# The router of the last token tile worked out ahead of its LayerNorm, and another unit of expert weights in the one-time slot

### What does this kernel compute?

```
h = _layer_norm(DEEPNORM_ALPHA * x + mix, ln1_g, ln1_b)      # (x - mu) * rsqrt(var + eps) * g + b
logits = (h @ w_router).astype(f32) + b_router
top_v, top_i = lax.top_k(logits, TOP_K)
gate_w = jax.nn.softmax(top_v, axis=-1)
...                                                          # tokens gathered by expert
    hh = xblk @ w_gu[e] + b_gu[e]                            # 1024 -> 2048
    act = (up + 1.0) * (gate * jax.nn.sigmoid(GLU_ALPHA * gate))
    return act @ w_down[e] + b_down[e]                       # 1024 -> 1024
...
y = _layer_norm(DEEPNORM_ALPHA * h + f, ln2_g, ln2_b)
```

### What does the change do?

For tile 1 the router product is taken on x ahead of the LayerNorm. With G = gain * W, logits = rstd * (x @ G - mu * colsum(G)) + colsum(bias * W) + b_router. The folded weights and their column sums are made once (a new product `fold`). x is transposed in four blocks of 256 columns, each as soon as its output projection is added, and the product accumulates over the blocks. VectorE does `route` in the middle of the LayerNorm of tile 1. The gather of tile 1 takes the normed rows in float32 as they are (8 products) where it took two fp32r parts (16 products); the parts are made later, for the other gathers. The count of tokens moves behind the first up unit. Fillers go from 12 to 7. The one-time slot holds unit 8 of the 192 (counted from 0) in place of unit 0, and unit 0 lies in the first of the eight slots; units from 9 on keep their slots.

```diff
-            + [("ht", 2, 0), ("ht", 2, 1), ("lg", 2), ("out", 0, 1), ("ht", 0, 0), ("ht", 0, 1), ("out", 1, 1), ("rk", 2)]
-            + [("lg", 0), ("out", 2, 1), ("rk", 0), ("out", 3, 1), ("ht", 1, 0), ("ht", 1, 1), ("lg", 1)]
+            + [("fold",), ("ht", 2, 0), ("ht", 2, 1), ("lg", 2), ("out", 0, 1), ("ht", 0, 0), ("ht", 0, 1), ("out", 1, 1)]
+            + [("rk", 2), ("lg", 0), ("xb", 0), ("out", 2, 1), ("rk", 0), ("xb", 1), ("out", 3, 1), ("xb", 2), ("lg", 1), ("xb", 3)]
...
-EARLY = 1
+LONE = 8
...
         def place(n):
-            return n - EARLY if n < EARLY else (n - EARLY) % SLOTS
+            return -1 if n == LONE else (n - (n > LONE)) % SLOTS
...
             def next_unit(n, m=None):
-                was_up, e, j = unit_at(n - SLOTS)
+                was_up, e, j = unit_at(n - SLOTS - (n - SLOTS <= LONE))
...
+            def turn_block(j):
+                pe.wait_ge(freed(("out", j, 1)), NO[("out", j, 1)] // 8 + 1)
+                o = claim(("xb", j))
+                for c in range(2):
+                    f0 = j * 256 + c * 128
+                    last = nc.tensor.transpose(o[:, c * 128:(c + 1) * 128], xr[:, 1, f0:f0 + 128], ident)
+                last.then_inc(full(("xb", j))[0], 1)
+
+            def router_block(j):
+                pe.wait_ge(xb_ready, j + 1)
+                for c in range(2 * j, 2 * j + 2):
+                    last = mm(bank(("lg", 1))[:, 0:NE], ot[:, c, 128:256], wr_gain[:, c, :], start=c == 0, stop=c == KC - 1)
+                return last
...
             router(0, 4)
+            turn_block(0)
             tokens_times("out", 2, 1, ga)
             ranks(0, 3)
+            turn_block(1)
             tokens_times("out", 3, 1, ga)
+            turn_block(2)
+            claim(("lg", 1))
+            router_block(0)
+            router_block(1)
...
-            for half in range(2):
-                first_gather(ORDER[:2], half, True)
+            turn_block(3)
+            first_gather(ORDER[:2], range(0, 2))
+            router_block(2)
+            router_block(3).then_inc(full(("lg", 1))[0], 1)
+            first_gather(ORDER[:2], range(2, 4))
+            released(7)
+            first_gather(ORDER[:2], range(4, 8))
+            ranks(1, 4)
             spare = claim(("gwt",))
-            keep_clock(2)
-            turn_h(1, 5)
-            keep_clock(2)
-            router(1, 6)
-            keep_clock(6)
-            ranks(1, 4)
...
-            keep_clock(2)
+            keep_clock(5)
...
-            pe.wait_ge(onehot_ready, 1)
-            pe.wait_ge(parts_ready, 3)
-            for half in range(2):
-                first_gather(ORDER[2:], half, False).then_inc(gathered, 1)
+            pe.wait_ge(oh1_ready, 1)
+            pe.wait_ge(h_ready, 5)
+            last_gather(0)
+            last_gather(1)
+            keep_clock(2)
             released(0)
             released(1)
-            expert_up(units(True, 0), 0, gathers=1)
+            expert_up(units(True, 0), 0, gathers=1, between=[count_tokens], after=(0,))
...
-                link(centred(xr[:, t, :], hrow[:, t, :], 128, t + 2, ln1[0], rstd))
-                scaled(hrow[:, t, :], 128, rstd, ln1[1], h_ready)
-                split_h(t + 1, t)
+                if t == 0:
...
+            dve.wait_ge(ln_step, normed[0])
+            V.bn_aggr(mv, st6).then_inc(var_ready, 1)
+            dve.wait_ge(var_ready, 3)
+            V.scalar_tensor_tensor(hrow[:, 1, 0:512], xr[:, 1, 0:512], mv[:, 0:1], ln1[0][:, 0:512], ALU.subtract, ALU.mult)
+            dve.wait_ge(std_ready, 3)
+            link(V.reciprocal(rstd, rstd))
             route(2, 1)
-            first_onehot(1).then_inc(onehot_ready, 1)
+            link(V.scalar_tensor_tensor(hrow[:, 1, 512:], xr[:, 1, 512:], mv[:, 0:1], ln1[0][:, 512:], ALU.subtract, ALU.mult))
+            for half in range(2):
+                part = hrow[:, 1, half * 512:(half + 1) * 512]
+                last = V.scalar_tensor_tensor(part, part, rstd, ln1[1][:, half * 512:(half + 1) * 512], ALU.mult, ALU.add)
+            last.then_inc(h_ready, 1)
+            dve.wait_ge(*full(("rk", 1)))
...
+                last = V.tensor_scalar(oh1[:, e * CAP:(e + 1) * CAP], cst("iota64"), rank[:, 1, e:e + 1], None, ALU.is_equal)
+            last.then_inc(oh1_ready, 1)
...
             link(last)
 
+            split_h(2, 1)
+
             dve.wait_ge(soft4_ready, 3)
```

More of the change, by code:

```diff
@@ L144 @@
 WRT = GA2 + 640
+OH1 = WRT + 256
+FOLD = BB + 1088
 SP = 17408
@@ L152 @@
 COLS = BGU + 512
-BR = COLS + 32
+BR = COLS + 42
 PACKED = BR + NE - CONST
@@ L156 @@
 MISC = DEC + 48
-ARENA = MISC + 64
-EARLY = 1
+ARENA = MISC + 48
+LONE = 8
 Y = 0
@@ L277, in build @@
         wrt = reg(WRT, 256, KC)
+        wr_gain = reg(FOLD, 256, KC)
+        wr_bias = reg(QE, 256, KC)
+        wr_sums = reg(FOLD + 256, 2 * NE, 2)
+        wr_rows = reg(FOLD + 320, 2 * NE, 2)
+        oh1 = reg(OH1, 128)
         pool_out_p = ar[0:PBUF, SP + 1024:SP + 1536]
@@ L281, in build @@
         ln2 = (reg(LN2, D), reg(LN2 + D, D))
-        LN2_FREE = (NE - 1) * UP_UNITS + 1 + EARLY
+        LN2_FREE = (NE - 1) * UP_UNITS + 2
         LATER_AT = SLOTS - EXP_UNITS
@@ L292, in build @@
         bgu = reg(BGU, 512, 16)
-        cols = reg(COLS, 26)
+        cols = reg(COLS, 42)
         dec = reg(DEC, 48, HEADS)
@@ L427, in build @@
         onehot_ready = sem("onehot_ready")
+        fold_ready = sem("fold_ready")
+        fold_done = sem("fold_done")
+        xb_ready = sem("xb_ready")
+        oh1_ready = sem("oh1_ready")
         parts_step = sem("parts_step")
@@ L524, in landed @@
         def landed(n, m=None):
-            if n < EARLY:
+            if n == LONE:
                 return alone_in, 16
             s = POSITIONS[place(n)]
-            value = 16 * (MIX_FILLS[s] + (n - EARLY) // SLOTS + 1)
+            value = 16 * (MIX_FILLS[s] + (n - (n > LONE)) // SLOTS + 1)
             return filled[s], value if m is None else m * (16 * PERIOD * EXP_UNITS // SLOTS) + value
@@ L534, in landed_later @@
             s = POSITIONS[pos]
-            return filled[s], b * 16 + 16 * (MIX_FILLS[s] + len(range(pos, NE * EXP_UNITS - EARLY, SLOTS)) + 1)
+            return filled[s], b * 16 + 16 * (MIX_FILLS[s] + len(range(pos, NE * EXP_UNITS - 1, SLOTS)) + 1)
         def by_chunk(view, t):
@@ L565, in _ @@
                     sp.wait_ge(*full(("v", 3, 2)))
-                    sp.dma_start(slot_view(-1), w_gu[0, 0, :, :]).then_inc(alone_in, 16)
+                    is_up, e, j = unit_at(LONE)
+                    sp.dma_start(slot_view(-1), (w_gu if is_up else w_down)[e, j, :, :]).then_inc(alone_in, 16)
             def load_unit(is_up, e, j, pos, halves=False):
@@ L596, in _ @@
                     sp.wait_ge(*full(FREE_AFTER[i]))
-                load_unit(*unit_at(i + EARLY), i)
-            first = UNIT_SEQ[(True, 3, 0)]
-            for n in range(SLOTS + EARLY, first):
+                load_unit(*unit_at(i), i)
+            first = LONE + SLOTS + 1
+            for n in range(SLOTS + 1, first):
                 next_unit(n)
@@ L924, in released, with first_gather, last_gather @@
                 pe.wait_ge(bank_free[n], LAST_USE[n])
-            def first_gather(tiles, half, first):
-                for c in range(4 * half, 4 * half + 4):
+            def first_gather(tiles, chunks):
+                for c in chunks:
                     for t in tiles:
                         for a in range(2):
[L931 to L934, removed]
+                            mm(ex[6 + c // 4][:, (c % 4) * 128:(c % 4 + 1) * 128], h_parts[a][t][:, c * 128:(c + 1) * 128],
+                               onehot[:, 0, t, :], start=t == tiles[0] and a == 0 and c % 4 == 0,
+                               stop=False, skip_group_check=True)
+            def last_gather(half):
+                for c in range(4 * half, 4 * half + 4):
+                    last = mm(ex[6 + half][:, (c % 4) * 128:(c % 4 + 1) * 128], hrow[:, 1, c * 128:(c + 1) * 128], oh1,
+                              start=False, stop=True, skip_group_check=True)
+                last.then_inc(gathered, 1)
             def keep_clock(n):
@@ L946, in _ @@
                 tokens_times("out", j, 0, ga)
+            pe.wait_ge(fold_ready, 1)
+            o = claim(("fold",))
+            mm(o[:, 0:2 * NE], cst("ones"), wr_sums.rearrange("p a e -> p (a e)"), start=True, stop=True)\
+                .then_inc(full(("fold",))[0], 1)
             turn_h(2, 1)
@@ L953, in _ @@
             router(0, 4)
+            turn_block(0)
             tokens_times("out", 2, 1, ga)
             ranks(0, 3)
+            turn_block(1)
             tokens_times("out", 3, 1, ga)
+            turn_block(2)
+            claim(("lg", 1))
+            router_block(0)
+            router_block(1)
             released(6)
-            released(7)
             pe.wait_ge(rows_zero, 1)
@@ L961, in _, with count_tokens @@
             pe.wait_ge(parts_ready, 2)
-            for half in range(2):
```

(77 more changed lines are left out.)

### What did one profiled run look like?

The page is one execution under the profiler, slowest core; times in us unless marked ns, Lnnn a source line. Parts: engine busy times, 40 slices in busy tenths (PEclk is TensorE's granted clock), DMA queues, the critical chain, the costliest instruction groups (busy, mean ns, idle before and its releaser), DMA issues.

```text
span 1261.1 us, 15516 instructions
## 1 busy us (share of the span) xinstructions
PE 1153.9 (91%) x6233; PEld 635.4 (50%) x6233; DVE 469.0 (37%) x801; ACT 248.9 (20%) x408; POOL 27.5 (2%) x44
## 2 busy tenths in 40 slices
PE   6999999999999999998898899989888988898884
PEld 6999999988543433433343233324233423343331
DVE  4576565665632233322222131322222222322135
ACT  4553444410211111101110111111111101110112
POOL 0000110200000000000000000000000000000001
PEclk9999999999999999999999999999999999999998
DMA  9536544782599999999999999999999999999993
GB/s 378 212 107 233 169 162 146 253 351 82 221 428 424 427 426 427 427 428 428 428 428 427 429 427 429 428 429 427 428 428 429 428 427 429 428 428 428 426 426 131
DMA packets 37945, 454.50 MB, mean 360 GB/s; under 512 B 4461, under 2 KB 4589, under 8 KB 9096
## 3 DMA queue, kind: packets, MB, share of 16 engines
q1 hardware_dynamic: 33744, 439.62, 83.6%
q0 software_dynamic: 4160, 14.29, 3.3%
HBM read 447.70 MB, written 6.31 MB: 360 GB/s over the span
## 4 chain that ended last, share of the span: by engine, by line
DMA 51%; PE 42%; DVE 4%; ACT 1%; issue 1%; SPq 0%; DVEq 0%; ACTq 0%
DMA ring<-in_w_gu 31%; DMA ring<-in_w_down 20%; PE bank L1024 12%; PE bank L713 12%; PE bank L1052 6%; PE bank L756 2%; PE bank L997 1%; PE bank L789 1%; PE bank L1076 1%; PE bank L848 1%; PE bank L835 1%; DMA ring<-in_w_mix 1%; PE bank L768 1%; PE bank L838 1%; DVE arena L1654 1%
## 5 line engine op out<-in xcount | busy, mean ns | idle before, releaser
L1024 PE MATMUL bank<-ring,arena 128*64 128x512 f32 x1504 | 338.4, 597 | 44.6 <-DMA ring<-in_w_gu 44.6
L1024 PEld LDWEIGHTS bank<-ring,arena 128*64 128x64 f32 x1504 | 103.5, 137 | 258.1 <-issue 180.5
L1052 PE MATMUL bank<-ring,arena 128*64 128x512 f32 x784 | 178.7, 598 | 18.1 <-DMA ring<-in_w_down 17.8
L713 PE MATMUL bank<-arena_r,ring_r 128*128 128x320 f32 x848 | 182.3, 316 | 0.0
L1893 DVE SCALAR_TENSOR_TENSOR arena_r<-bank,arena,arena_r 64x512 fp32r<-64x512 f32 x62 | 46.5, 749 | 289.9 <-ACT arena_r L1425 289.5
L713 PEld LDWEIGHTS bank<-arena_r,ring_r 128*128 128x128 f32 x848 | 138.8, 188 | 0.6 <-issue 0.4
L1856 DVE COPY arena<-bank 128x512 f32<-128x512 f32 x32 | 22.1, 692 | 290.0 <-PE bank L1024 290.0
L1024 PE MATMUL bank<-arena 128*64 128x512 f32 x528 | 119.9, 597 | 7.9 <-DMA arena<-in_w_gu 7.7
L1052 PEld LDWEIGHTS bank<-ring,arena 128*64 128x64 f32 x784 | 54.1, 137 | 122.0 <-issue 99.3
L1413 ACT ACTIVATE arena<-bank 128x512 f32<-128x512 f32 x32 | 19.1, 598 | 420.3 <-PE bank L1024 420.3
L1516 DVE TENSOR_TENSOR ring_r<-ring,ring_r 128x1024 fp32r<-128x1024 f32 x56 | 67.7, 1223 | 55.4 <-ACT ring_r L1240 55.2
(11 more groups left out here) (263 smaller groups left out, 935.0 us busy)
## 6 DMA issues: line engine op xcount, KB each, us to landing
ring<-in_w_gu SPq DMA_DIRECT2D x94, 2048.0 KB, 35.0
ring<-in_w_down SPq DMA_DIRECT2D x48, 2048.0 KB, 35.2
arena<-in_w_gu SPq DMA_DIRECT2D x33, 2048.0 KB, 35.3
ring<-in_w_mix SPq DMA_DIRECT2D x32, 1024.0 KB, 5.1
arena<-in_w_down SPq DMA_DIRECT2D x15, 2048.0 KB, 35.0
arena<-in_state_gla POOLq DMA_DIRECT2D x4, 1024.0 KB, 7.0
out<-arena POOLq DMA_DIRECT2D x4, 1024.0 KB, 5.3
alone<-in_w_gu SPq DMA_DIRECT2D x1, 2048.0 KB, 9.5
```

Of the source, the lines that this page charges most:

```text
L713: last = mm(o[:, 0:NT], w[a][:, c, f0:f0 + 128], rhs[b][:, c, :], start=c == 0 and a + b == 0, stop=c == chunks - 1 and a == 1)
L1024: last = mm(ex[i][side * CAP:(side + 1) * CAP, :], xgt[:, 2 * j + c, block * CAP:(block + 1) * CAP], w[:, c, i * D + side * 512:i * D + (s ...
L1052: last = mm(out[side * CAP:(side + 1) * CAP, :], actt[:, 4 * j + c, :], w[:, c, side * 512:(side + 1) * 512], start=j == 0 and c == 0, sto ...
```

### What were the times without the change?

| | before |
|---|---|
| median of 3 runs, us | 1263.88 (1263.73 to 1265.6) |
| profiled execution, us | 1262.74 |
| its span, us | 1261.1 |
| granted TensorE clock, mean | 0.995 |
| TensorE busy | 1153.9 us, 91% |
| VectorE busy | 469.0 us, 37% |
| ScalarE busy | 248.9 us, 20% |
| chain that ended last | DMA 51%, PE 42%, DVE 4% |
| DMA in 12 us, 286 to 298 us | 0 to 4 GB/s |
| DMA from 340 us on | 423 to 434 GB/s in most windows |

### What was expected?

Reading expert weights was taken to bound the kernel from the second expert on. An experts' start 3.0 us earlier plus 0.6 us left of the slot gave 3.6 us, so 1260.3 us, range 1257.6 to 1262.4.

### Did it help?

About level: a run takes 0.22% less time than it did.

| | before | after |
|---|---|---|
| median of 13 runs each, us | 1263.73 (1262.37 to 1265.79) | 1260.4 (1260.01 to 1262.93) |
| ratio after / before | | 0.9978, 95% interval 0.997 to 0.9986 |
| profiled execution, us | 1262.74 | 1262.93 |
| its span, us | 1261.1 | 1261.3 |
| TensorE busy, us | 1153.9 | 1156.6 |

What follows compares the result with a forecast made beforehand.

Steps and rivals of the forecast that it cites:

- the stream of weights: Expert weight loads: a 2.1 MB unit takes 4.9 us, an up unit on TensorE 3.5; their start and holes set the time.
- the 3.5 us that the slot brings: First refill waits for the first unit (3.6 us after the experts' start), not the second (7.1 us): 3.5 us earlier.
- a hole: Tenth load of the stream waits for unit 10, third expert's first up unit; about 2.9 us lost, 0.6 us of slot stays.
- from the second expert on: From the second expert to the end, reading expert weights was claimed to bound the kernel, at 4.9 us per unit.
- The start of the experts: From the output projection to the first up product: start at about 323.5 instead of 326.52, 3.0 us earlier.
- added transposes: On TensorE, they move the output projection's end from 312.55 to about 313.2.
- The one-hots: On VectorE after the top four (1.9 us) and half passes of 0.7 us: forecast to be ready at 321.6.
- the gather and two fillers: On TensorE before the first up product: float32 gather of 8 products and two fillers, 1.6 us, behind fillers ending at 321.9.
- VectorE's slack: Before VectorE's first copy of an expert: 6.08 us of slack, which takes the deferred split of 1.9 us.
- The slower outcome: VectorE work behind the rank stalls the first experts, some 5 us: 1265.5 us; a slower time had chance 0.05.
- faster by over 0.2%: Whole kernel's time against the kernel before: faster by over 0.2% given 0.76, within 0.2% given 0.19.

Runs made afterwards that it cites:

- the whole change: The changed kernel, with a slot's weight read out of PSUM over all 128 partitions; 1260.77 us, ratio 0.9973 to the kernel before.
- the router's part alone: The changed kernel with the one-time slot holding unit 0 again, units from 1 on as before; 1260.98 us, ratio 0.9981 to the kernel before.
- The slot alone: The kernel before with unit 8 in the one-time slot and unit 0 in the first of eight, router as before; 1262.13 us, ratio 0.9989.
- the edit to the slot's weight: On the changed kernel, weight read from PSUM over all 128 partitions into its own column, not over 64; 1260.77 us.

### Why was the prediction right?

The forecast was 1260.3 us, and 1260.4 us was measured. It rested on three claims: the time follows the stream of weights; the experts start earlier by 3.0 us; of the 3.5 us that the slot brings, a hole takes all but 0.6 us. The first held for the end of the kernel, though not from the second expert on as it was put, and the third held. The second was 0.9 us too large. Where "distances" are named below, they are times in the profile counted from the start of the samples' output projection, which the change does not touch.

**The main cause of the outcome.** Counted from the start of the samples' output projection, the first refill is issued 5.5 us earlier than before (2.1 us since the experts start earlier, 3.4 us since unit 0 gives its slot free in place of unit 1), but the last weights are only 2.4 us earlier. Most of the missing 3.1 us is a hole in the stream: its tenth load waits until TensorE has used the first up unit of the third expert, which lies behind a gather of 5.4 us for the next pair of experts, and from 376 to 380 us only 131 to 168 GB/s flow where it was 422 before. With another unit in the one-time slot (unit 12 for unit 8, nothing else altered) the stretch ran at 434 GB/s and the kernel took 1257.4 us, against 1260.77 us for the whole change: the whole lead of the stream then reached the end. The gain of the change is so the router's part, 1.6 us by the distances when it was run alone, and 0.8 us of the slot.

**That the stream bounds the end.** Right for the end. With the router's part alone the first refill came 1.6 us earlier and the last products of TensorE 1.6 us earlier. But "from the second expert on" is too early: in the kernel before TensorE waits for a load for the first time at 544.5 us, and until then it works on units that landed earlier. This does not touch the sum, since the stream itself runs at 427 to 428 GB/s from 400 to 1200 us, so a late start or a hole stays in it until TensorE has caught up.

**The hole.** Right, and of the size forecast. The forecast was 2.9 us. By the traffic from 370 to 385 us, 3.3 us are missing in the whole change and 0.4 us already in the kernel before, so 2.9 us more. Closing it gave back 3.1 us at the last products and 3.4 us in the medians, though only 1.9 us at a product in the middle of the stream, which stays open. The slot alone gave 0.75 us by the distances and 1.1 us in the medians, where its refill came 3.4 us earlier.

**The start of the experts.** This is the step that was mis-sized: 3.0 us forecast, 2.1 us measured. The forecast put the last projection's end 0.65 us later, for added transposes, and put a wait of VectorE for the added product of the column sums at nothing. In the changed kernel VectorE waits for it, idle for 7.45 us, while TensorE does the four projections of tile 0. So the LayerNorm of tile 0 is late, TensorE waits for its rows, and the last projection ends 1.3 us later, not 0.65. With that product moved ahead of the four projections, the experts started 0.7 us earlier and the last projection ended 0.6 us later than in the kernel before; that kernel took 1259.4 us, a ratio of 0.9973 to the kernel before, which is also that of the whole change, so the times alone do not show this step. The remaining 0.2 us lie between the last projection and the experts: 10.55 us, forecast 10.3. There two errors nearly cancel. The one-hots came 8.0 us after the projection's end (forecast 8.4, and 0.3 more until earlier fillers end), but the gather and two fillers took 2.45 us and not 1.6: the 8 products in float32 show as 16 instructions of 0.13 us each (2.05 us), as many as the 16 fp32r products before (1.98 us). The float32 gather takes the split off VectorE's path and nothing off TensorE.

**VectorE's slack.** Right: the deferred split of 1.9 us and the later one-hots cut the idle time before the first copy of an expert from 6.08 to 4.88 us, and nothing waited for them. The slower outcome (1265.5 us) needed that slack to be used up. (With its 5 us added to 1260.3 it would be 1265.3 us.)

So the close agreement of the number owes something to chance: the distances in the profile give 2.4 us of gain, the medians of two sets of runs give 3.3 and 2.4 us for the same work and their ratios 2.8 and 3.4 us, and the forecast was 3.6 us. Nor is it resolved whether the kernel is faster by over 0.2%, as was held most likely: the ratio says 0.22%, with an interval of 0.14 to 0.3%.

### What carries over to other kernels?

Starting a stream earlier helps only as far as every later load is already released when the queue gets to it: lay the release time of each slot's last reader against the queue's own pace, and look for the one reader that stands behind other work (here a gather). A spare buffer is worth most where it bridges that reader, not at the head of the stream: the same buffer, moved on from unit 0, gave 0.8 us at unit 8 and 4.0 us at unit 12 in the distances to the last products. And a new small product that a second engine waits for must be put where its issuer reaches it early, however cheap it is.

### What did the runs show of the hardware?

The profiled executions of the changed kernel and of the same kernel with the edit to the slot's weight show the granted TensorE clock at a mean of 0.92 from 20 to 40 us, so for a part of it at the lower of its two levels, 1.2 GHz. Windows of the changed kernel:

```profile
20.00:40.00 20.00, 20.00 (x119) 18.87 (x119) 7.45 (x9) 5.96 (x9) 1.82 (x2) 0.92 1.01 400
```

```profile
36.00:38.00 2.00, 2.00 (x9) 1.48 (x8) 1.92 (x3) 0.00 (x0) 0.01 (x1) 0.74 0.97 373
38.00:40.00 2.00, 2.00 (x9) 2.00 (x8) 1.86 (x4) 0.00 (x0) 0.00 (x0) 0.50 1.02 369
40.00:42.00 2.00, 2.00 (x14) 2.00 (x14) 0.87 (x1) 0.00 (x0) 0.00 (x0) 0.90 0.20 70
```

and its chain of waits, then that of the kernel before:

```profile
10.33 6.56 PE bank L740 x24
...
36.87 12.32 PE bank L725 x72
```

```profile
10.16 5.34 PE bank L728 x24
...
35.48 10.78 PE bank L713 x72
```

TensorE had waited 10.3 us for its first operands in the one and 10.2 us in the other, and then worked without a pause in both; the same 24 and 72 products took 1.2 and 1.5 us longer. These two make up nearly all of the 3 us by which the whole profile is late, and they are not the same thing. The 1.5 us fall in the time of the lower clock, 27 us into uninterrupted work. The 1.2 us fall between 10.3 and 16.9 us, where the windows show a granted clock of 1.00. There the first 24 products took from 5.1 to 6.6 us in the seven profiles, where another 24 of that shape took 3.5 us later; the granted clock does not show why.

The dip is not in every execution of the kernel. Of the 13 of the changed kernel two have a mean granted clock of 0.992 and took 1262.93 and 1262.7 us; the others have 0.994 or 0.995 and took 1260.01 to 1260.99 us. The profiles of the kernel before, of the slot alone, of the router alone, of unit 12 in the slot and of the early column sums have 1.00 from 20 to 40 us. What decides it was not tried.
